# Joining a token's two expert rows inside the expert loop instead of after it

**Profile.** One profiled execution on the slowest core, in us unless ns is written; L12 is line 12 of the kernel. 1 busy time (PEld: TensorE's weight loads), 2 busy tenths in 40 slices (PEclk: granted clock), 3 DMA queues, 4 the chain that ended last, 5 costly groups with the idle time before them and its releaser, 6 DMA issues.

```text
span 1159.7 us, 17030 instructions
## 1 busy us (share of the span) xinstructions
PE 1073.6 (93%) x6970; PEld 527.5 (45%) x6970; DVE 457.5 (39%) x1060; ACT 252.9 (22%) x480; POOL 114.5 (10%) x215
## 2 busy tenths in 40 slices
PE   7999999999998999999998999999989999989940
PEld 4666665767754564555553333333333333323310
DVE  4799998280047772233263111111111111111127
ACT  4300112102553882321221010011001110101014
POOL 0000000000055000000231111111111111111000
PEclk9999999899999899999988999999999999999975
DMA  8121124005001204000796999999999999999949
GB/s 318 31 98 37 33 74 73 1 1 140 1 21 53 98 2 173 25 30 37 311 413 237 385 419 419 420 419 393 419 419 420 419 420 405 420 420 419 417 164 368
DMA packets 56081, 271.73 MB, mean 234 GB/s; under 512 B 9537, under 2 KB 14465, under 8 KB 31553
## 3 DMA queue, kind: packets, MB, share of 16 engines
q1 hardware_dynamic: 47536, 248.14, 54.1%
q0 software_dynamic: 6720, 17.86, 3.9%
q10 hardware_dynamic: 1744, 4.61, 1.0%
HBM read 251.20 MB, written 23.57 MB: 237 GB/s over the span
## 4 chain that ended last, share of the span: by engine, by line
PE 67%; DVE 17%; DMA 10%; ACT 4%; SPq 1%; issue 1%; POOLq 0%; ACTq 0%; DVEq 0%
PE psA L1160 22%; PE psB L1188 10%; DVE psC L1701 7%; DMA arena<-in_w_down 5%; PE psA L1010 5%; PE psB L1010 4%; PE psA L687 3%; PE psB L687 3%; PE psC L811 3%; DMA arena<-in_w_up 2%; PE psC L1145 2%; PE psA L830 2%; DMA arena<-expert_rows 1%; DVE arena L1701 1%; PE psC L1010 1%; ACT arena L1439 1%
## 5 line engine op out<-in xcount | busy, mean ns | idle before, releaser
L1160 PE MATMUL psA<-arena 128*32 128x512 f32 x2688 | 294.9, 595 | 7.5 <-DMA arena<-in_w_up 5.3
L1160 PEld LDWEIGHTS psA<-arena 128*32 128x32 f32 x2688 | 85.5, 110 | 199.6 <-issue 195.7
L1188 PE MATMUL psB<-arena 128*32 128x512 f32 x1344 | 150.6, 599 | 7.1 <-DMA arena<-in_w_down 6.4
L687 PE MATMUL psA<-arena 128*128 128x360 f32 (+1 forms) x384 | 121.0, 474 | 7.7 <-DVE arena L1575 7.7
L2167 DVE TENSOR_TENSOR arena<-psA,arena 128x512 f32<-128x512 f32 x21 | 14.5, 691 | 275.0 <-issue 241.8
L687 PE MATMUL psB<-arena 128*128 128x360 f32 (+1 forms) x384 | 121.8, 477 | 0.0
L687 PEld LDWEIGHTS psA<-arena 128*128 128x128 f32 x384 | 73.5, 193 | 51.9 <-DMA arena<-in_w_cm 7.6
L687 PEld LDWEIGHTS psB<-arena 128*128 128x128 f32 x384 | 74.3, 194 | 44.9 <-issue 2.9
L1701 DVE SCALAR_TENSOR_TENSOR psC<-arena,params,psC 128x1024 f32<-128x1024 f32 x70 | 89.8, 1282 | 0.0
L1188 PEld LDWEIGHTS psB<-arena 128*32 128x32 f32 x1344 | 43.1, 110 | 99.0 <-issue 96.0
L2172 DVE SCALAR_TENSOR_TENSOR arena<-psB,phase_tables,arena 128x1024 f32<-128x1024 f32 x21 | 26.9, 1283 | 129.9 <-PE psB L1188 129.9
(11 more groups left out here) (433 smaller groups left out, 1161.1 us busy)
## 6 DMA issues: line engine op xcount, KB each, us to landing
arena<-in_w_gate SPq DMA_DIRECT2D x64, 1024.0 KB, 19.9
arena<-in_w_up SPq DMA_DIRECT2D x64, 1024.0 KB, 21.8
arena<-in_w_down SPq DMA_DIRECT2D x64, 1024.0 KB, 28.3
arena<-expert_rows SPq DMA_DIRECT2D x16, 512.0 KB, 10.4
arena<-in_w_cm SPq DMA_DIRECT2D x15, 512.0 KB, 3.7
arena<-in_xT SPq DMA_DIRECT2D x8, 544.0 KB, 8.1
arena<-in_w_out SPq DMA_DIRECT2D x1, 4096.0 KB, 12.3
arena<-in_x_rows SPq DMA_DIRECT2D x8, 512.0 KB, 7.3
```

The lines of the kernel that those rows point to most:

```text
L687: mm = te.matmul(AB[j % 2][:, 512 * b:512 * b + hi - lo], wring[:, j % 4, k * P:(k + 1) * P], xn[:, k, lo:hi], start=(k == 0), stop=(k == ...
L1160: mm = te.matmul(psA[tile, m * FF:(m + 1) * FF], xgT[:, k, tile], (wg, wu)[m][o % RG][:, k, :], start=(k == 0), stop=(k == KT - 1))
L1188: mm = te.matmul(psB[tile, n * 512:(n + 1) * 512], hT[:, k * P + c * TW:k * P + c * TW + TW], w, start=(k == 0), stop=(k == 3))
```

**Timings so far.**

| what | value |
|---|---|
| median of 3 runs | 1162.52 us (1159.87 to 1163.15) |
| profiled execution | 1161.62 us |
| its span | 1159.7 us |
| PE busy | 1073.6 us (93%) |
| DVE busy | 457.5 us (39%) |
| ACT busy | 252.9 us (22%) |
| POOL busy | 114.5 us (10%) |
| DMA, mean over the span | 234 GB/s |
| DMA in most slices of the expert loop | 416 to 421 GB/s |
| software queue q0 (row gathers and scatters) | 17.86 MB |

**Computes.**

```python
h = x + mixed
hn = _rmsnorm(h, p['g_ffn']).reshape(b * l, D_MODEL)
h = h + _hier_moe(hn, p)          # two experts of 32 for each token

def expert_block(args):           # inside _hier_moe, for blocks of rows of one expert
    rows, e = args
    xb = hp[rows]
    a = xb @ p['moe_w_gate'][e]
    v = xb @ p['moe_w_up'][e]
    return (jax.nn.silu(a) * v) @ p['moe_w_down'][e]

y = jnp.zeros((t + 1, d), out.dtype).at[row_tok].add(out * row_w[:, None])
...
y_prompt = _rmsnorm(yp, g_final)
y_sample = _rmsnorm(ys, g_final)
```

**Modification.** For each token the expert row whose slot comes earlier is its first row, the other its second. The loop scatters first rows to `first_rows` in DRAM, gathers for each second row the first row of its token (the partner), adds it, norms the sum, and scatters y straight to the two outputs with two indirect DMAs (prompt and sample rows; indices out of bounds are skipped). The pass after the loop goes. Row tiles (`orow`) become three instead of one, gathered row places (`xg`) two instead of three; ScalarE scales a quad's rows one quad earlier in its order; the square for the norm uses psC. GpSimd's order in a round is: scatter of first rows, gather of scales, scatter of the y of the quad before, gather of rows four quads ahead, gather of partners. `first_rows` is filled once with `x_rows` before the routing, and `g_final` is loaded at the start of the loop. `code` tells first and second rows apart in the slot tables: VectorE compares the two blocks of a token with three more instructions in each step of the routing. The loop for slots beyond the capacities is rewritten in the same manner.

```diff
-        actg, hmid, hT = (m4.take(FF) for _ in range(3))
-        orow = m4.take(D)
-        xg = [xg0, m4.take(D), arena2[:, (NT - 1) * D:NT * D]]
-
-        FREED = E - RG
-        freed_at = 8192
-        gfin_row = freed_at // D + 4
-        gfin = arena1[:, gfin_row * D:(gfin_row + 1) * D]
-        rows = [arena1[:, n * D:(n + 1) * D] for n in range(24) if n != gfin_row]
-        og = [rows[2 * i:2 * i + 2] for i in range(NT)]
-        yrow = [og[i][0] for i in range(NT)]
-        f3 = Arena(arena3)
-        sqrow = [f3.take(D) for _ in range(2)]
+        hT, hmid = (m4.take(FF) for _ in range(2))
+        xg = [xg0, arena2[:, (NT - 1) * D:NT * D]]
+        orow = [m4.take(D), m4.take(D), small[:, 0:D]]
+        gfin = m4.take(D)
+        partner = tables[:, 0:D]
...
+            sp.dma_start(first_dram, a["x_rows"]).then_inc(s_gffn, 16)
...
+            sp.dma_start(gfin, a["g_final"]).then_inc(s_gffn, 16)
...
-            sp.wait_ge(spilled, 1)
-            for i in range(NT):
-                for k in range(2):
-                    sp.dma_start(og[i][k][0:NTOK[i], :], out_dram[k * T + i * P:k * T + i * P + NTOK[i], :]
-                                 ).then_inc(s_og[i], 16)
-            for i in range(NT):
-                sp.wait_ge(f_dve_y, i + 1)
-                dst = o["y_p"][tok(i), :] if i < NT - 1 else o["y_s"]
-                sp.dma_start(dst, yrow[i][0:NTOK[i], :]).then_inc(s_yo, 16)
...
             def turn_rows(q):
 
-                te.wait_ge(s_xg[q % 3], 16 * (q // 3 + 1))
+                te.wait_ge(s_xg[q % 2], 16 * (q // 2 + 1))
                 if q:
                     te.wait_ge(m_xte, q)
+                if q >= 4:
+                    te.wait_ge(*y_act.at(q - 4, "sq"))
                 for k in range(KT):
-                    mm = te.transpose(psC[:, k * P:(k + 1) * P], xg[q % 3].rearrange("p (m k) -> p k m", k=KT)[:, k, :],
+                    mm = te.transpose(psC[:, k * P:(k + 1) * P], xg[q % 2].rearrange("p (m k) -> p k m", k=KT)[:, k, :],
                                       ident)
                 mm.then_inc(m_xt, 1)
...
             def activated(q):
                 ac.wait_ge(m_gu, GC * q + GC // 2)
                 if q:
-                    ac.wait_ge(m_hm, q)
-                ac.activation(actg, psA[:, 0:FF], ACT.Silu).then_inc(m_sil, 1)
...
             def rows_scaled(q):
 
                 ac.wait_ge(s_tab[q % 2], 16 * (q // 2 + 1))
-                if q:
-                    ac.wait_ge(s_os, 16 * q)
-                ac.activation(orow, xg[q % 3], ACT.Identity, scale=scales[q % 2][:, 1:2]).then_inc(m_dnA, 1)
-
+                if q >= 3:
+                    ac.wait_ge(s_yo[q % 3], 32 * (q // 3))
+                ac.activation(orow[q % 3], xg[q % 2], ACT.Identity, scale=scales[q % 2][:, 1:2]).then_inc(m_dnA, 1)
+
+            def squared(q):
+
+                ac.wait_ge(joined, q + 1)
+                ac.wait_ge(m_xte, min(q + 4, NQ))
+                ac.activation(psC[:, 0:D], orow[q % 3], ACT.Square, accum_out=ssum[:, q % 2:q % 2 + 1]
+                              ).then_inc(*y_act.of("sq"))
+                ac.wait_ge(*y_act.at(q, "sq"))
+                ac.activation(hrs[:, q % 2:q % 2 + 1], ssum[:, q % 2:q % 2 + 1], ACT.Sqrt, scale=1.0 / D, bias=eps4
+                              ).then_inc(*y_act.of("rms"))
+
+            ac.wait_ge(rt_dve, RT["table"])
+            ac.dma_start(tab_dram.rearrange("(p n) c -> p (n c)", p=P), gate_table.rearrange("p k i c -> p (k i c)")
+                         ).then_inc(s_hst[0], 16)
             for q in range(NQ):
                 activated(q)
-                if q:
-                    rows_scaled(q - 1)
+                rows_scaled(q)
                 product_moved(q)
-                if q == 0:
-                    ac.wait_ge(rt_dve, RT["table"])
-                    ac.dma_start(tab_dram.rearrange("(p n) c -> p (n c)", p=P), gate_table.rearrange("p k i c -> p (k i c)")
-                                 ).then_inc(s_hst[0], 16)
-            rows_scaled(NQ - 1)
+                if q >= 2:
+                    squared(q - 2)
+            squared(NQ - 2)
+            squared(NQ - 1)
...
-            for i in range(NT):
-                M = NTOK[i]
-                ac.wait_ge(f_dve_sum, i + 1)
-                ac.activation(sqrow[i % 2][0:M, :], og[i][0][0:M, :], ACT.Square, accum_out=ssum[0:M, i:i + 1]
-                              ).then_inc(*f_act.of("sq"))
-                ac.wait_ge(*f_act.at(i, "sq"))
-                ac.activation(hrs[0:M, i:i + 1], ssum[0:M, i:i + 1], ACT.Sqrt, scale=1.0 / D, bias=eps4[0:M]
-                              ).then_inc(*f_act.of("rms"))
...
+            def tokens_of(ps, sec, asg_at, tok_at, kk):
+
+                linkr(ve.tensor_scalar(sec, ps, -2.0 * T, 2.0 * T, ALU.is_lt, ALU.mult))
+                linkr(ve.scalar_tensor_tensor(out=asg_at, in0=ps, scalar=2.0 * T, in1=sec, op0=ALU.add, op1=ALU.add))
+                linkr(ve.tensor_scalar(kk, asg_at, float(T), float(-T), ALU.is_ge, ALU.mult))
+                linkr(ve.tensor_tensor(tok_at, kk, asg_at, ALU.add))
+
+            def destinations(tok_at, sec, tmp, first, other, sample):
+
+                linkr(ve.tensor_tensor(first, tok_at, sec, ALU.add))
+                linkr(ve.scalar_tensor_tensor(out=tmp, in0=sec, scalar=-1.0, in1=tok_at, op0=ALU.mult, op1=ALU.add))
+                linkr(ve.tensor_scalar(tmp, tmp, 2.0 * T, None, ALU.add))
+                linkr(ve.tensor_copy(other, tmp))
+                linkr(ve.tensor_scalar(sec, tmp, float(TP), 8.0 * T, ALU.is_lt, ALU.mult))
+                linkr(ve.tensor_scalar(tmp, tmp, float(-TP), None, ALU.add))
+                linkr(ve.tensor_tensor(sample, tmp, sec, ALU.add))
...
             def multiplied(q):
                 ve.wait_ge(m_sil, q + 1)
                 ve.wait_ge(m_gu, GC * (q + 1))
-                if q:
-                    ve.wait_ge(m_ht, q)
-                ve.tensor_tensor(hmid, psA[:, FF:2 * FF], actg, ALU.mult).then_inc(m_hm, 1)
+                ve.tensor_tensor(hmid, psA[:, FF:2 * FF], hmid, ALU.mult).then_inc(m_hm, 1)
 
             def rows_added(q):
                 ve.wait_ge(m_dn, DC * (q + 1))
                 ve.wait_ge(m_dnA, q + 1)
-                ve.scalar_tensor_tensor(out=orow, in0=psB[:, 0:D], scalar=scales[q % 2][:, 0:1], in1=orow,
-                                        op0=ALU.mult, op1=ALU.add).then_inc(m_dnD, 1)
-
+                ve.scalar_tensor_tensor(out=orow[q % 3], in0=psB[:, 0:D], scalar=scales[q % 2][:, 0:1],
+                                        in1=orow[q % 3], op0=ALU.mult, op1=ALU.add).then_inc(m_dnD, 1)
+
+            def rows_joined(q):
+
+                ve.wait_ge(s_part, 16 * (q + 1))
+                ve.tensor_tensor(orow[q % 3], orow[q % 3], partner, ALU.add).then_inc(joined, 1)
+
+            def normalised_rows(q):
+
+                ve.wait_ge(*y_act.at(q, "rms"))
+                if q == 0:
+                    ve.wait_ge(s_gffn, 80)
+                inv = hrs[:, q % 2:q % 2 + 1]
+                ve.reciprocal(inv, inv).then_inc(y_inv, 1)
+                ve.wait_ge(y_inv, q + 1)
+                ve.scalar_tensor_tensor(out=orow[q % 3], in0=orow[q % 3], scalar=inv, in1=gfin, op0=ALU.mult,
+                                        op1=ALU.mult).then_inc(y_done, 1)
+
+            linkr(ve.tensor_tensor(gs, m2, m1, ALU.subtract), "dm")
+            linkr(ve.tensor_tensor(d4, lgt[:, :, 0:G], bc(m4, 2, G), ALU.subtract), "d4")
             rows_moved(0)
+            table_rows(slotm, slotc, tile_of)
+            linkr(ve.tensor_copy(slot_row, slotc), "rows")
+            gates()
             beyond()
-            table_rows(NQ)
+            destinations(slotm, slots, tile_of, slot_first, slot_second, slot_ys)
+            linkr(ve.memset(partner, 0.0))
             for q in range(NQ):
                 multiplied(q)
                 if q + 1 < NQ:
                     rows_moved(q + 1)
-                if q == 0:
-                    gates()
+                if q >= 2:
+                    rows_joined(q - 2)
                 if q:
                     rows_added(q - 1)
+                if q >= 2:
+                    normalised_rows(q - 2)
                 if q == 1:
                     ve.wait_ge(rt_pe, 6)
                     ve.tensor_copy(spill_eid[0:1, :], psB[0:1, 1024 + BLOCKS:1024 + 2 * BLOCKS])
                 if 1 <= q < 1 + 2 * NT:
                     spill_hots(q - 1)
-            ve.wait_ge(rt_pe, 6 + 2 * NT)
-            linkr(slots_out(psB[:, 1024:1024 + BLOCKS], BLOCKS, NQ))
-            table_rows(BLOCKS)
             rows_added(NQ - 1)
+            rows_joined(NQ - 2)
+            normalised_rows(NQ - 2)
+            rows_joined(NQ - 1)
+            normalised_rows(NQ - 1)
...
-            def summed(i):
-
-                M = NTOK[i]
-                ve.wait_ge(s_og[i], OG_AT[i])
-                ve.tensor_tensor(og[i][0][0:M, :], og[i][0][0:M, :], og[i][1][0:M, :], ALU.add).then_inc(f_dve_sum, 1)
-
```

(182 more changed lines are left out.)

129 lines of the change are left out of this document (66 added, 63 removed).

**Outcome.** The kernel now needs 5.0% more time.

The changed kernel takes 1221.1 us (median of 4, 1218.34 to 1225.93) against 1162.84 us (median of 4, 1159.87 to 1166.69) for the kernel before on the same chip: a ratio of 1.050, with a 95% interval of 1.048 to 1.053. It is 58 us slower. The profiled execution took 1218.34 us, and its span is 1216.5 us.

What follows compares the result with a forecast made beforehand. A ring of waits in the loop, 24.5 to 26 us a turn, was to outgrow TensorE's 22.8 us. The terms were 1162.5 + 27 - 14 = 1175 us; the forecast was 1174 us, range 1145 to 1198.

Steps and rivals of the forecast that it cites:

- a ring of waits inside the loop: In the expert loop: y landing, row scale, gather of coming rows, partner gather, join and next y; 24.5 to 26 us a turn.
- TensorE's 22.8 us a quad: Expert loop: TensorE's pace between scatters of neighbouring quads, which the ring was said to exceed.
- the length of one turn: Ring in the loop: 1.3 + 8.6 + 1.15 + 1.3 + 8.7 + 5.8 = 27 us, taken as 24.5 to 26 us.
- an excess of 2.2 us over 18 quads: Expert loop: each turn 2.2 us too long, 40 us over 18 quads, 27 us after taking off 13.
- a lag of 13 us: Expert loop: the buffers absorb a lag of about 13 us before TensorE waits.
- Half-filled transfers: Partner and y transfers in the loop move about half the rows, so the turn was lowered from 27 to 24.5 to 26 us.
- waiting for added rows: Expert loop: once the buffers' lag of about 13 us is used up, TensorE waits for the added rows.
- The end: After the last down product nothing is read back; about 33 us at loaded latencies remain, so 10 to 14 us are lost.
- The added traffic: Expert loop: the extra 4.4 MB of row traffic is hidden because the loop has become slower.

**Why the prediction was right in direction and wrong in size.**

**The main cause, which was named.** The forecast was 1174 us (1145 to 1198) and slower; the kernel took 1221.1. The prediction said that a ring of waits inside the loop would outgrow TensorE's 22.8 us a quad. It did, and for the reason given. GpSimd queues the partner gather behind the gather of rows four quads ahead; that gather waits for ScalarE's row scale, and the row scale waits until an earlier y has landed. Two landings, of about 11 us each where weights are flowing, then stand in series for each quad: one turn took 29.0 us on average, 32.4 us in a stretch with weights flowing, against 23.7 us a quad before. With the partner gather put ahead of the other, and all bytes and packets kept, the kernel took 1158.5 us in place of 1221.1, though the partner rows took nearly as long to land (9.5 us in place of 9.9).

**The term that was mis-sized.** The step that failed is the length of one turn. The sum of latencies measured in the kernel before gave 27 us. Partner and y transfers hold about half the rows of a full gather, so the prediction took off time for them and set 24.5 to 26 us, and from an excess of 2.2 us over 18 quads, less a lag of 13 us, it had 27 us for the loop. The turn was 29.0 us on average and the loop 76 us longer.

- The two landings were longer than assumed. The sum had 8.6 us for y and 8.7 for the partner rows, from transfers of the kernel before. In the turn of 32.4 us (y scatters issued at 1053.83 and 1086.25 us) they were 11.06 and 10.84 us, 4.6 us more. The rest of the sum held: 1.33 us to the second scatter (1.3 said), 1.16 for the row scale (1.15), 1.35 to the partner issue (1.3) and 5.81 from the join to the next scatter (5.8), with 0.8 us between row scale and gather that it left out.
- Half-filled transfers hardly land sooner. When the partner gather moved the rows of all slots, its median landing rose only from 9.9 to 10.9 us, and the sample y, with 64 rows in all, took 10.3. At most about 1 us a landing was to be taken off, and from landings that were themselves some 2 us too short.
- So the excess was taken as 2.2 us a turn, when 29.0 is 6.2 us above 22.8 and 5.3 above the 23.7 of the kernel before. Over 16 turns 5.3 us are 85 us; the loop grew by 76. The 9 us between may be the lag that the buffers took up, for which the prediction had 13 us without a row to show it; no run isolates it.

The prediction's own 27 us, kept as it stood, would have given 18 x 4.2 = 76 less 13 = 63 us for the loop, nearer to the 76 that was measured.

**The clock, which was left out.** The prediction had no term for TensorE's clock. In the loop its mean granted clock fell from 0.99 of the upper level to 0.93 while its idle time rose from 13.2 to 71.9 us, and the same products kept it busy 17 us longer (499.5 in place of 482.2). No step of a turn in the profile's chain is TensorE's, and with the partner gather put ahead the clock was 0.98 again, so these 17 us look like a part of the time that the ring leaves and not like a second cause; no run separates them.

**Where TensorE stopped.** The prediction had TensorE waiting for added rows. It waited 67.4 us for the square that ScalarE writes into psC, before the transposes of coming rows. With the square moved elsewhere the kernel took 1222.7 us and TensorE waited 44.0 us before the down product and 19.7 us for coming rows instead: these waits sum to nearly the same, so the square in psC did not make them, and the place where TensorE stops did not set the time.

**The end.** Said to lose 10 to 14 us; it lost 17 (27.6 us after the last down product in place of 44.9), because the landings there, with the weights at an end, are short: the last partner gather, issued at 1199.84 us, had landed by 1203.98 us.

**The added traffic.** The prediction hid the 4.4 MB of added row traffic in a slower loop. With the partner gather put ahead, a part of it may show: the end is 20 us shorter than in the kernel before (25.1 us after the last down product), but the loop is 16.6 us longer (512.0 in place of 495.4), so the kernel gains only 4 us. The turn there is 24.4 us against 23.7, and TensorE waits 17.5 us for weights in place of 11.7. 4.5 MB at the 416 GB/s of that loop are an estimated 11 us, and 16 turns of 0.7 us are 11 us too.

**What the runs leave open.** That the traffic adds about 11 us is worked out, not isolated, and the other 6 us of the longer loop are not explained. Nor is it shown why the landings grew from about 8.6 to about 11 us; each stood right behind another transfer on the software queue, and putting the partner gather ahead of the row gather shortened its landing by only 0.4 us. The other edge of the ring, the wait of the row scale for a free row place, was not cut.

**What to carry to other kernels.**

When stores and loads move into a loop that saturates the DMA, list for each new wait what released it, follow it until it closes on itself, and sum the ring with landings as they are under the load of the new loop (here some 11 us, where transfers of the old loop took 8.6); compare it with the period of the engine that paces the loop. On an engine that issues transfers in order, a transfer behind a wait inherits that wait: here the exchange of two adjacent issues was worth 62.6 us. Take little off a landing for rows that are skipped: here half of the rows were worth 1.0 us of 10.9.

**What the runs showed of the hardware.**

- An indirect transfer of rows lands almost as late with few of its 128 rows in bounds as with all: the partner gather 9.9 us after its issue and, with twice the rows, 10.9; the sample scatters, which hold 64 rows in 21 transfers, 10.3. Without the 21 sample scatters the software queue had 3,024 packets fewer (15,792 to 12,768), 144 for each; the 63 transfers that the change adds brought 9,072, again 144 each. When the partner gather moved full rows, all packets together stayed at 61,604, and those under 512 bytes fell from 17,105 to 16,017, by 1,088, the number of rows it moved beyond the 1,088 partner rows: an index out of bounds leaves a small packet in place of its row. The Trainium skill, "DMA: Bandwidth & Descriptors", section "The descriptor swizzle", counts for a transfer of 1 MiB to 128 partitions nine descriptors a side on each of 16 engines, eight for data and one for completion; that is 144. The traces count packets, and of these row transfers (512 KB when full) each has 144, nearly empty ones too, so they agree with it.
- The landing of such a transfer goes with what else is being moved. The sample scatter landed in 2.42 us in a gap between weights, with the DMA at 74 GB/s, and in 11.06 us with the DMA at 413 GB/s. The Trainium skill, on the same page, section "Anatomy of one DMA — SWDGE (gpsimd) path", fits a transfer as 2.0 us plus its bytes at 436 GB/s, an estimate of 3.2 us for 512 KB and of 2.0 us for an almost empty one. The 2.42 us in the gap is close to that; the 10 to 11 us in the loop with weights flowing are not, and there the measurement decides.
